# GLA level weights: the first level's query product moved from VectorE to GpSimd

**Profile.** How to read it: one execution, slowest core, us unless ns; L and a number is a source line. 1 busy time by engine, 2 the same in 40 slices (tenths; PEclk the granted TensorE clock), 3 DMA queues, 4 the chain that set the end, 5 groups by cost and what they waited for, 6 DMA issues and landing times. The chain is left out here.

```text
span 2358.1 us, 26561 instructions
## 1 busy us (share of the span) xinstructions
PE 2075.6 (88%) x10892; PEld 1341.8 (57%) x10892; DVE 806.8 (34%) x1694; ACT 365.8 (16%) x607; POOL 143.7 (6%) x214
## 2 busy tenths in 40 slices
PE   6998998985899988999899899779999789887876
PEld 3477457642688865555555485546888644333332
DVE  4267157466654232111111124676111321111111
ACT  2122023001211021111111211102110201000001
POOL 1004003200100000000000010014000100000000
PEclk8999999997999998999999899889999979989898
DMA  8340250132067458999999932200433689999996
GB/s 323 107 179 1 85 206 8 48 141 108 1 252 275 172 216 344 429 430 431 430 431 429 392 135 78 72 1 12 143 125 125 258 337 429 430 429 429 430 428 272
DMA packets 112075, 564.15 MB, mean 239 GB/s; under 512 B 11037, under 2 KB 17889, under 8 KB 86885
## 3 DMA queue, kind: packets, MB, share of 16 engines
q1 hardware_dynamic: 111566, 562.56, 59.1%
q10 hardware_dynamic: 407, 0.13, 0.0%
HBM read 561.62 MB, written 1.05 MB: 239 GB/s over the span
## 5 line engine op out<-in xcount | busy, mean ns | idle before, releaser
L661 PE MATMUL ps<-arena 128*128 128x256 f32 (+1 forms) x2304 | 638.3, 438 | 25.6 <-PEq L336 14.0
L661 PEld LDWEIGHTS ps<-arena 128*128 128x128 f32 x2304 | 440.1, 192 | 214.9 <-issue 164.6
L2759 PE MATMUL ps<-arena 128*32 128x512 f32 x1024 | 139.3, 665 | 39.6 <-DMA arena<-in_w_e_up 35.5
L2022 PE MATMUL ps<-arena 128*128 128x256 f32 (+1 forms) x448 | 130.0, 451 | 4.1 <-DMA arena<-in_w_in 2.4
L1803 PE MATMUL ps<-arena 128*32 128x512 f32 x1024 | 123.6, 599 | 9.2 <-issue 9.1
L1847 PE MATMUL ps<-arena 128*128 128x256 f32 x512 | 125.7, 401 | 0.7 <-ACT arena L1899 0.7
L601 DVE SCALAR_TENSOR_TENSOR arena<-arena 128x512 f32<-128x512 f32 x168 | 123.8, 751 | 4.6
L2022 PEld LDWEIGHTS ps<-arena 128*128 128x128 f32 x448 | 86.6, 195 | 46.6 <-issue 33.9
L1847 PEld LDWEIGHTS ps<-arena 128*128 128x128 f32 x512 | 99.7, 200 | 15.7 <-ACT arena L1899 1.6
L2759 PEld LDWEIGHTS ps<-arena 128*32 128x32 f32 x1024 | 29.5, 116 | 126.9 <-issue 88.1
L1838 PE MATMUL ps<-arena 128*32 128x512 f32 x512 | 70.7, 624 | 20.7 <-DMA arena<-in_w_down 13.5
(11 more groups left out here) (452 smaller groups left out, 2431.3 us busy)
## 6 DMA issues: line engine op xcount, KB each, us to landing
arena<-in_w_gate SPq DMA_DIRECT2D x34, 2048.0 KB, 30.2
arena<-in_w_in SPq DMA_DIRECT2D x33, 2048.0 KB, 7.8
arena<-in_w_up SPq DMA_DIRECT2D x33, 2048.0 KB, 30.9
arena<-in_w_down SPq DMA_DIRECT2D x32, 2048.0 KB, 28.1
arena<-in_w_e_gate SPq DMA_DIRECT2D x32, 2048.0 KB, 29.1
arena<-in_w_e_up SPq DMA_DIRECT2D x32, 2048.0 KB, 25.2
arena<-in_w_e_down SPq DMA_DIRECT2D x32, 2048.0 KB, 33.0
arena<-in_w_ada SPq DMA_DIRECT2D x12, 2048.0 KB, 8.5
```

The lines of the kernel that those rows point to most:

```text
L661: ins = pe.matmul(self.ps[:, n % NBANK, 0:cols], lhsT(w, k), rhs(w, k), start=k == 0, stop=k == kt - 1)
L2022: ins = pe.matmul(ps[:, n % NBANK, 0:TOK if kind == "b" else SEQ], w[:, k, t % 4 * P:(t % 4 + 1) * P], cols[kind](k), start=k == 0, stop=k ...
L2759: ins = pe.matmul(ps[q * CAP:(q + 1) * CAP, n, :], xe[e // pair % 2][:, 4 * h + q, e % pair * CAP:(e % pair + 1) * CAP], mat(b)[:, q, n * ...
```

**Starting point.**

- median of 3 runs: 2357.06 us (2353.69 to 2359.96)
- the profiled execution: 2359.91 us, its span 2358.1 us
- TensorE matmul busy (PE): 2075.6 us, 88% of the span
- TensorE weight load busy (PEld): 1341.8 us, 57%
- VectorE busy (DVE): 806.8 us, 34%
- ScalarE busy (ACT): 365.8 us, 16%
- GpSimd busy (POOL): 143.7 us, 6%
- key products, line 966, GpSimd: 112 instructions, 57.8 us, mean 549 ns
- query products, line 1001, VectorE: 112 instructions, 277 to 747 ns, median 540 ns

**Computes.**

```python
def gla_scan(q, k, v, logf, s0):
    mask = jnp.tril(jnp.ones((CHUNK, CHUNK), dtype=bool))

    def step(s, inp):
        qc, kc, vc, lc = inp
        b = jnp.cumsum(lc, axis=2)
        diff = b[:, :, :, None, :] - b[:, :, None, :, :]
        w = jnp.exp(jnp.where(mask[:, :, None], diff, -jnp.inf))
        a = jnp.einsum('bhtk,bhtsk,bhsk->bhts', qc, w, kc)
        o = a @ vc + jnp.einsum('bhtk,bhkv->bhtv', qc * jnp.exp(b), s)
        bl = b[:, :, -1]
        s = jnp.exp(bl)[..., None] * s + jnp.einsum('bhsk,bhsv->bhkv', kc * jnp.exp(bl[:, :, None] - b), vc)
        return s, o
...
    o_f, s_f = gla_scan(q, kf, v, lff, s_f)
    o_b, s_b = gla_scan(flip_t(q), flip_t(kb), flip_t(v), flip_t(lfb), s_b)
    o = from_heads(o_f + flip_t(o_b))
```

**Patch.** GpSimd computes the query product of level 0 after the seven key products of an item, and signals the keys' semaphore after it; VectorE computes the query products of levels 1 to 6 and the state query. The product itself moves into a helper, `weigh_query`. The scores wait for both semaphores, as before.

```diff
--- before.py
+++ after.py
@@ -885,6 +885,13 @@
         def by_half(a, first, second, m):
 
             return bass.AP(a.tensor, a.offset + first, [a.ap[0], [2 * m, P // (2 * m)], [second + m - first, 2], [1, m]])
+
+        def weigh_query(eng, i, lev):
+            h, c = works[i]
+            m = P >> (lev + 1)
+            by = lambda a: a.rearrange("p (n two m) -> p n two m", two=2, m=m)
+            return eng.tensor_tensor(by(XQ[i % 2][:, lev, :]), by_half(G[i % 2][:, 0, lev, :], (LEVELS + 1) * P, 0, m),
+                                     by(q[:, h, (c - 2) * P:(c - 1) * P]), ALU.mult)
         with nc.Block() as block:
             @block.tensor
             def _(pe):
@@ -966,7 +973,7 @@
                         ins = pool.tensor_tensor(XK[i % 2][:, lev, :].rearrange("p (n two m) -> p n two m", two=2, m=m),
                                                  by_half(G[i % 2][:, 0, lev, :], 0, (LEVELS + 1) * P, m),
                                                  by_half(kk[:, h, c * P:(c + 1) * P], 0, 4 * TOK, m), ALU.mult)
-                    ins.then_inc(xk, 1)
+                    weigh_query(pool, i, 0).then_inc(xk, 1)
 
             @block.vector
             def _(dve):
@@ -995,11 +1002,8 @@
                     if i >= 3:
                         dve.wait_ge(omade, i - 2)
                     own = q[:, h, (c - 2) * P:(c - 1) * P]
-                    for lev in range(LEVELS):
-                        m = P >> (lev + 1)
-                        by = lambda a: a.rearrange("p (n two m) -> p n two m", two=2, m=m)
-                        dve.tensor_tensor(by(XQ[i % 2][:, lev, :]), by_half(G[i % 2][:, 0, lev, :], (LEVELS + 1) * P, 0, m), by(own),
-                                          ALU.mult)
+                    for lev in range(1, LEVELS):
+                        weigh_query(dve, i, lev)
                     dve.tensor_tensor(QD[i % 3], G[i % 2][:, :, LEVELS, :], bcast(own.unsqueeze(1), [P, 2, P]), ALU.mult).then_inc(xq, 1)
                 parts(0)
                 for i in range(n):
```

**After the run.** About level: a run takes 0.30% less time than it did.

| | before | after |
|---|---|---|
| median of 20 runs | 2357.29 us (2351.16 to 2363.41) | 2350.79 us (2344.84 to 2356.03) |
| after over before | | 0.9970, 95% interval 0.9960 to 0.9979 |
| span of the profiled execution | 2358.1 us | 2350.7 us |
| VectorE busy | 806.8 us | 799.9 us |
| GpSimd busy | 143.7 us | 153.3 us |

The medians differ by 6.5 us; the interval of the ratio allows a gain of 5.0 to 9.4 us. In the two traces the two blocks that the change touches shrank by 3.69 and 3.68 us, 7.4 us together. The two spans differ by the same 7.4 us, but that equality is chance: the first block started 3.0 us earlier in the trace of after, and the stages behind the second block took 2.9 us longer. (Before the change the two blocks end at 240.23 and 435.05 us, later than the round figures given earlier.)

A forecast was written before the change was run, and what follows sets the result against it. No single engine was taken to bound the block, but a two-item loop of about 12.5 us. Eight items saving 0.45 us (3.6) or 0.2 us (1.6), taken as 2.5 us, gave 2354.5 us, range 2349 to 2360.

The forecast's parts named there:

- only one item of a pair pays: In each half's last block, one item's VectorE queries lie on the 12.5 us pair path; the other's have slack.
- four paying items in a half: One paying item per pair in the last blocks: eight items over both halves, 0.45 us each without loss.
- the loss in the mask: Longer GpSimd work runs into VectorE's mask; if it slows that, about half of the 0.45 us is given back.
- what one product is worth: One of VectorE's seven query products leaves the path, saving 3.14 / 7 = 0.45 us an item.
- The sum without the loss: Eight paying items over both halves at 0.45 us each, the mask not slowed: 3.6 us gained.
- both items of every pair paid: Condition in the last blocks for a gain over 0.3%, given a chance of 0.12.
- The other side: GpSimd's keys arrive last in every item, adding 16 x 0.51 = 8 us, 2365 us; slower had chance 0.07.

**Why the prediction was right in direction and range but too small by more than half.**

The forecast was a gain of 2.5 us in a range of 2349 to 2360 us; the kernel went from 2357.29 to 2350.79 us, a gain of 6.5 us.

**Main cause.** The change acts in the last block of each GLA half, in which eight items (0 to 7) run one behind the other. Each of the two blocks lost 3.7 us in the traces (56.25 to 52.56 us in the first), in two parts of nearly equal size. 2.06 us are shorter waits of TensorE, whose scores wait for VectorE's mask of the item before: the scores of items 3, 5 and 7 each came 0.62 to 0.65 us sooner behind those of the item before, and the other items brought 0.14 us on balance. The other 1.63 us are TensorE's clock: before, TensorE stood 2.33 us ahead of the block's last scores, the granted clock fell, and the time from those scores to the next stage was 9.24 us; after, it stood 1.68 us, the clock stayed at 1.00, and the same work took 7.61 us. That the second part is the clock was shown with no product moved at all: seven idle matmuls in that gap left the start of the last scores where it was (47.00 us from the block's start, 47.01 before), kept the clock at 1.00, and cut the block from 56.25 to 54.61 us, the kernel to 2351.0 us (ratio 0.9977, 0.9964 to 0.9989). The change made in the last item of each half alone brought 2.27 of the 3.69 us; made in all items but the last, 1.42 us.

**Right: only one item of a pair pays in the steady part.** The prediction read from the timeline that two items form one loop of 12.5 us, in which VectorE's products of one item lie on the path and those of the other have slack. Two items took 12.49 us before and 11.81 us after. From item 2's scores to item 3's, and from item 4's to item 5's, it became 0.65 us less, and the waits for the mask there, 0.51 us each, were gone; the steps to items 2, 4 and 6 changed by 0.02 to 0.08 us. The prediction counted four paying items in a half. Before, the scores of items 1, 3, 5 and 7 waited for the mask. Items 3, 5 and 7 paid in full. At item 1 the wait of 1.67 us vanished too, but the matmuls there now ran at the low clock, and the step from item 0's scores to item 1's fell by only 0.22 us (5.55 to 5.33 us).

**Wrong: the loss in the mask.** The prediction had two sums, 3.6 us, and 1.6 us with half of the moved 0.45 us given back, since GpSimd, busy for longer, would slow the mask as it slows the products; it took 2.5 us between them. The mask took 1.21 us before, where GpSimd had ended ahead of it (at 216.97 us, the mask starting at 217.17); 1.21 us after, where GpSimd worked beside it for its first 1.0 us (to 207.87 us, the mask starting at 206.86); and 1.21 us where GpSimd's product was added and VectorE kept its own. The products and the state query read both operands from SBUF; the mask reads one of them from PSUM. The Trainium skill, page "SBUF — State Buffer", section "SBUF: two separate sides", says that VectorE and GpSimd share one pair of SBUF ports as an exclusive lock, and that VectorE needs it for an instruction with two SBUF inputs. The traces agree: the state query took 0.86 us beside GpSimd and 0.41 us alone, the mask is the same either way. No run changes the mask's operand alone, so that the PSUM operand is what spares it is argued, not shown.

**Wrong in size: what one product is worth.** The prediction took the mean of the seven, 3.14 / 7 = 0.45 us. From the start of the products to the start of the mask it was 3.85 us before and 3.19 us after, 0.66 us less. While both engines work on products, these start in turn: VectorE's at 214.00, 214.46 and 214.93 us, GpSimd's at 213.89, 214.35 and 214.82 us in the trace of before. From VectorE's first product to its state query it was 3.07 us with seven products and 2.53 us with six, 0.54 us less, a whole turn and more; the other 0.12 us are the state query itself, 0.86 us before and 0.74 us after.

**Missed: the clock.** The prediction put no term on the clock and none on the block's last items. The trace of before had the price: the same fourteen records of score matmuls took 1.80 us in the steady part and 3.06 us behind the last gap. The Trainium skill, page "TensorE: Matmul & The Clock Gate", section "What's actually happening", says that the granted clock has two levels, 1.2 and 2.4 GHz, set by how busy TensorE has been. The rows agree: the low stretches, 0.50 of the full clock from 231.5 to 234.5 us of before, lie behind waits.

**What was luck.** The sum without the loss, 3.6 us, is near the 2 x 2.06 = 4.1 us that the shorter waits brought in the traces, as fewer items paid in full than it counted and each was worth more than it took. The result lies in the range because the range was wide: nearly half of the traces' gain came from the clock, for which the prediction had no term. A gain above 0.3% was given a chance of 0.12, if both items of every pair paid. They did not, and the ratio still came to 0.9970.

**The other side.** GpSimd becoming the last arrival, at 0.51 us in every item, was named as the way to a slower kernel. It happened in one item of eight: at the head of the block the first scores waited for GpSimd's query product and started 0.21 us later (4.24 against 4.03 us from the first key product). In the other items the mask ended later than GpSimd, from item 2 on by only 0.2 us.

**Where the gain ended.** After the change TensorE is busy for 11.80 of 11.80 us in the steady part, and GpSimd's product of 0.46 us ends 0.2 us ahead of the mask. By these rows another product moved from VectorE finds no wait left to remove there, and GpSimd would come last; this was argued, not run. How the 7.4 us of the traces come to 6.5 us between the medians stays open; the interval of 5.0 to 9.4 us holds both. As a low clock does not follow every such gap, the clock's part may well differ from one execution to the next.

**What to carry to other kernels.**

Look at the ends of a pipelined block as well as at its steady part: a wait ahead of the last items can cost more in clock behind it (1.63 us here) than a shorter wait saves in itself (0.65 us here), and a shorter wait or a few idle matmuls in it won that back. Before work is moved from VectorE to GpSimd, count turns and not mean durations: here the products of the two engines went in turn, and a moved one was worth 0.66 us and not its mean of 0.45 us, while the mask, with one operand in PSUM, took 1.21 us with and without GpSimd beside it. Split such a change by item; the pieces that pay are seen at once in the starts of the matmuls, where the timing of the whole has noise of the same size as the gain.

**What the runs showed of the hardware.**

- A wait of TensorE of about the same length is or isn't followed by the low clock: after 2.37 us, in two halves of one execution, the clock fell once and once stayed. In the traces of the two kernels and the four experiments, the waits of 2.30 to 2.37 us in these blocks were followed by the low clock in nine of ten cases, those of 2.22 us and less in none.
- The price of a low stretch depended on what waits: 0.18 us at the head of the block, 0.09 us of it left at the block's end, where TensorE else waited 1.25 us for the mask; 1.63 us at its tail, where all that followed hung on TensorE.
- Seven added matmuls that compute nothing of use, in a wait of 2.33 us, made the kernel faster, 2351.0 against 2357.17 us (ratio 0.9977, 0.9964 to 0.9989).
